# Products that nobody reads in TensorE's waits of the second mixer

## The chip, the cores and the metric

The kernel runs on one core of a Trainium2 chip. The metric is the device time of one execution in microseconds, the median of several runs.

## The reference

One inference step of a two-layer trunk for 256 prompt tokens and 32 sample tokens. The first layer mixes with an mLSTM and a retention, the second with a gated DeltaNet; each is followed by a mixture of 32 experts. The change lies in the kernel's second mixer:

```python
def gdn_scan(q, k, v, beta, g, s0):
    """S_t = e^{g_t}(I - b_t k_t k_t^T) S_{t-1} + b_t k_t v_t^T, o_t = S_t^T q_t, blockwise"""
...
    def step(s, inp):
        qc, kc, vc, bc, gc = inp
        G = jnp.cumsum(gc, axis=-1)
        diff = G[..., :, None] - G[..., None, :]
        gam = jnp.where(lower, jnp.exp(jnp.where(lower, diff, 0.0)), 0.0)
        a = jnp.where(strict, bc[..., :, None] * jnp.einsum('bhid,bhjd->bhij', kc, kc) * gam, 0.0)
        tri = a + eye
        eg = jnp.exp(G)
        u = lax.linalg.triangular_solve(tri, vc * bc[..., None], left_side=True, lower=True, unit_diagonal=True)
        w = lax.linalg.triangular_solve(tri, kc * (bc * eg)[..., None], left_side=True, lower=True, unit_diagonal=True)
        v_new = u - jnp.einsum('bhld,bhde->bhle', w, s)
        o = (jnp.einsum('bhld,bhde->bhle', qc * eg[..., None], s)
             + jnp.einsum('bhij,bhje->bhie', jnp.einsum('bhid,bhjd->bhij', qc, kc) * gam, v_new))
...
```

## The kernel before

The 288 tokens are three tiles: two of 128 prompt tokens and one of 32 sample tokens. In the second mixer the first tile (`t == 0`) is worked together with the sample's 32 tokens, then the second (`t == 1`); the triangular systems are inverted in four levels of 32x32 blocks, then pairs and halves. TensorE, VectorE and ScalarE pass each piece on through two lanes, L0 and L1, of two PSUM banks each; `lane.open` waits until the bank to be filled has been emptied, and `lane.close` announces a filled one. In the second tile, products of the output and gate projections already stand between the steps. After the mixer come the router and the 32 experts, whose weights go through eight slots of 2 MB as these come free.

Of the kernel before, what the change touches and what calls it, by code (L numbers as in the profile page):

```python
# [19 lines left out]
P = 128  # L20
# [106 lines left out]
def trunk(nc, a):  # L127

    with ExitStack() as ctx:
# [26 lines left out]
        def cst(name):  # L156
            o, w = CONST[name]
            return const[:, o:o + w]
# [106 lines left out]
        L0, L1 = lanes  # L265
# [46 lines left out]
        def _(pe):  # L312
# [15 lines left out]
            def idle_products(n, bank=5, src=cst("rot_cos")[:, P:2 * P]):  # L328

                for _ in range(n):  # L330
                    mm(banks[bank][:, 0:P], src, src)

            def norm(idle):
                idle_products(idle, 3)
                for t in range(TILES):
                    hn_dve.wait(pe)
                    flip_half(HN, t, 0, L0)
                    hn_act.wait(pe)
                    flip_half(HN, t, 1, L0)
                ht_dve.wait(pe, 3)  # L340
# [113 lines left out]
            def row_broadcast(n, lane=L0, src=tmp):  # L454


                E["diag_ready"].wait(pe)
                bank = lane.open(pe)
                last = mm(heads4(bank[:n, :])[:, :, :n], ones[:n, :n], src[:n, :, :n])
                lane.close(last)  # L460
# [139 lines left out]

            def layer_c():
                norm(8)
                small_projection(16, 2, 6, beside=range(1))
                for c in range(1, 24):
                    project(c, L1)
                    if c == 4:
                        cumulate(8)
                project_gates(0, 6, range(KT), None)
                E["z_ready"].wait(pe)
                n = P  # L610
                for t in range(2):
                    c = COL[t]
                    if not t:
                        sample_tokens(0)
                    to_tokens(t, range(6))
                    if t:
                        for k in range(5):
                            output_part(0, k)
                    else:
                        sample_tokens(1)  # L620
                        sample_scalars()
                    for i, base in enumerate((0, 4, 8, 12)):
                        E["qkn_ready"].wait(pe)
                        lane = lanes[i % 2]
                        bank = lane.open(pe)
                        for h in range(4):
                            last = flip(bank[:, h * P:h * P + n], TM[:n, base + h, :], n)
                        lane.close(last)
                        if t and not i:
                            extra_free.append((lane.full.sem, lane.full.made))  # L630
                    if t:
                        output_part(0, 5)
                    E["qkT_dve"].wait(pe)
                    E["qkT_act"].wait(pe)
                    last_row(t, 8)
                    if not t:
                        sample_decay()
                    for f in range(2):
                        row_broadcast(n, L0, src=(tmp, Sm)[f])
                    if not t:  # L640
                        sample_flip_qk()
                    gates = None
                    for f in range(2):
                        bank = L0.open(pe)
                        for h in range(4):
                            last = mm(bank[:n, h * P:h * P + n], kT[f][:, h, :n], kT[f][:, h, :n])
                        L0.close(last)
                        if t:
                            output_part(0, 6 + f)
                        else:  # L650
                            gates = project_gates(0, 7, range(4 * f, 4 * f + 4), gates)
                        E["a_ready"].wait(pe)
                        bank = L1.open(pe)
                        for h in range(4):
                            last = flip(bank[:n, h * P:h * P + n], tmp[:n, h, :n], n)
                        L1.close(last)
                    if not t:
                        sample_scores()
                    block_scores(t)
                    for lv in range(4):  # L660
                        if t:
                            gates = project_gates(1, 6, (2 * lv,), gates)
                        else:
                            gates = project_gates(2, 6 + lv // 2, range(4 * (lv % 2), 4 * (lv % 2) + 4), gates)
                        block_level_y(t)
                        if t:
                            gates = project_gates(1, 6, (2 * lv + 1,), gates)
                        elif lv == 0:
                            sample_read_state()
                        block_level_t(t)  # L670
                    gates = None
                    if t:
                        gates = project_gates(1, 7, (0,), gates)
                    pairs_y()
                    E["u_ready"].wait(pe)
                    if t:
                        gates = project_gates(1, 7, (1,), gates)
                    else:
                        sample_new_values()
                    pairs_t()  # L680
                    if t:
                        gates = project_gates(1, 7, (2,), gates)
                    halves_y()
                    if t:
                        gates = project_gates(1, 7, (3,), gates)
                    else:
                        sample_output_scores()
                    halves_t()
                    if not t:
                        sample_state()  # L690
                    for f in range(2):
                        E["tu_ready"].wait(pe)
                    E["state_ready"].wait(pe)
                    for f in range(2):
                        if t:
                            gates = project_gates(1, 7, range(4 + 2 * f, 6 + 2 * f), gates)
                        half(t, f, lambda h: qT[f][:, h, :n], lambda h: kT[f][:, h, :n], 16 + 4 * f, delta=True)
                        if not t:
                            if f:
                                S["yT"].wait(pe)  # L700
                                for p in range(2):
                                    piece_in[p].wait(pe, 16)
                                output_sample(side)
                            else:
                                sample_flip_y()
                    if t:
                        flip_x(2)
                        flip_x(0)
                    for f in range(2):
                        finish_half(t, f)  # L710
                scratch_free.append((L1.full.sem, L1.full.made))
                E["out_taken"].wait(pe)
                E["router_w"].wait(pe)
                router_logits(2)
                router_logits(0)
                y_transposed()
                for p in range(2):
                    w = W[:, p, :].rearrange("p (k n) -> p k n", k=KT)
                    bank = L0.open(pe)
                    for k in range(KT):  # L720
                        last = mm(bank[:, :], zT[:, k, COL[1]:COL[1] + P], w[:, k, :], k == 0, k == KT - 1)
                    L0.close(last)
                    piece_done.append((L0.full.sem, L0.full.made))
# [13 lines left out]
            def sample_scalars():  # L737

                bank = side.open(pe)
                mm(bank[:, 0:8], cst("rep")[:32, :], beta[:32, 16:24])  # L740
                mm(bank[:, 8:16], cst("rep")[:32, :], bcum[:32, 16:24])
                side.close(mm(bank[:, 16:24], ident[:32, 31:32].to_broadcast([32, P]), bcum[:32, 16:24]))
# [43 lines left out]
            def block_level_y(t):  # L786

                E["tu_ready"].wait(pe)
                bank = L0.open(pe)
                for f, h, r_ in blocks():  # L790
                    c = 4 * f + h
                    last = mm(bank[r_, 32 * c:32 * c + 32], AT[f][r_, h, r_], blkT[r_, c, :])
                if not t:
                    for f, h, r_ in heads8():
                        last = mm(own(bank, h, 256 + 32 * f, 32), s_a[r_, 2, f, :], blkT[r_, 8 + f, :])
                L0.close(last)
# [1670 lines left out]
```

## Time and profile before

| | |
|---|---|
| median of 3 runs | 1556.78 us (1554.5 to 1558.46) |
| profiled execution, its own time | 1560.26 us |
| span of the profile | 1558.4 us |
| TensorE busy | 1200.9 us (77%) |
| VectorE busy | 508.1 us (33%) |
| ScalarE busy | 252.0 us (16%) |
| mean granted TensorE clock | 0.882 |
| data moved | 453.85 MB, 291 GB/s in the mean |

Spans are read from the start of the profiled execution. The granted clock is the TensorE clock that the chip's throttle allowed, as a share of full speed (2.4 GHz). The chain of waits is followed back from the last instruction to what released it.

### The profile page before, as it was taken

The page shows a single profiled execution, that of the slowest core. Times are in us where ns is not written, and L with a number is a line of the kernel's source. Part 1 is how long each engine was busy: PE and PEld are TensorE (multiplying, and loading weights), DVE is VectorE, ACT ScalarE, POOL GpSimd, SP SyncE. Part 2 cuts the span into 40 slices and gives each one's busy share as a digit, 9 for nine tenths or more (in the row PEclk, how much of TensorE's full clock was granted, in tenths as well). Part 3 has the DMA queues.
Part 4 walks back from the last instruction along what each step waited for, and adds up shares of the span by engine and source line. Part 5 has one row for each costly group of instructions (what it writes and reads, how often), then busy time and mean ns, then how long its engine had stood idle before and what let it go on. Part 6 is the DMA issues. An engine that isn't in the chain of part 4 may idle for free.

```text
span 1558.4 us, 27514 instructions
## 1 busy us (share of the span) xinstructions
PE 1200.9 (77%) x11632; PEld 781.2 (50%) x11632; DVE 508.1 (33%) x1282; ACT 252.0 (16%) x631; POOL 70.8 (5%) x107
## 2 busy tenths in 40 slices
PE   8998889876776676775899776988867677578665
PEld 6776655643443443443477555555544344344342
DVE  1033444530321322321345745452432232132132
ACT  2122212210100100100321411322110010010011
POOL 2000000100000000000200101111000000000000
PEclk9999898897888988888999888998998789887898
DMA  9742111999999999999634100047799999999995
GB/s 285 162 83 101 61 62 58 405 422 426 426 425 427 426 425 428 425 426 420 178 117 154 56 4 15 1 162 285 297 426 425 428 424 428 426 425 428 426 425 227
DMA packets 61185, 453.85 MB, mean 291 GB/s; under 512 B 5552, under 2 KB 6096, under 8 KB 28352
## 3 DMA queue, kind: packets, MB, share of 16 engines
q1 hardware_dynamic: 59216, 448.35, 71.6%
q0 software_dynamic: 1904, 4.58, 1.2%
q8 instruction: 48, 0.79, 0.2%
q14 instruction: 17, 0.14, 0.0%
HBM read 449.55 MB, written 3.35 MB: 291 GB/s over the span
## 4 chain that ended last, share of the span: by engine, by line
PE 54%; DMA 32%; DVE 8%; issue 3%; ACT 2%; SPq 1%; POOL 0%; DVEq 0%; ACTq 0%; POOLq 0%
PE bank L314 52%; DMA W<-in_moe_w_up 31%; PE bank L317 2%; DVE zT L2052 1%; DMA W<-in_conv_state 1%; DVE HN L1375 1%; SPq L2205 1%; ACT zT L1342 1%; DVE HN L1395 1%; DVE zT L2057 0%; DVE TM L1375 0%; DVE HT L1375 0%; DVE W L1375 0%; DMA X<-in_x_prompt 0%; DVE W L1395 0%
## 5 line engine op out<-in xcount | busy, mean ns | idle before, releaser
L314 PE MATMUL bank<-W,zT 128*32 128x256 f32 (+1 forms) x6336 | 506.6, 450 | 185.6 <-DMA W<-in_moe_w_up 151.8
L314 PEld LDWEIGHTS bank<-W,zT 128*32 128x32 f32 (+1 forms) x6336 | 261.2, 128 | 392.2 <-issue 289.9
L314 PE MATMUL bank<-HT,W 128*128 128x294 f32 x896 | 230.8, 417 | 3.7 <-ACT zT L1121 2.8
L314 PEld LDWEIGHTS bank<-HT,W 128*128 128x128 f32 x896 | 171.2, 193 | 58.7 <-issue 4.6
L2052 DVE TENSOR_TENSOR zT<-zT,bank 64x256 f32<-64x256 f32 x64 | 27.1, 423 | 403.4 <-ACT zT L1342 403.1
L2063 DVE COPY zT<-bank 32x256 f32<-32x256 f32 x128 | 53.3, 417 | 162.5 <-PE bank L314 160.5
L314 PE MATMUL bank<-const,zT 64*128 64x64 f32 (+2 forms) x320 | 46.0, 289 | 69.9 <-DVE zT L2052 68.6
L314 PE MATMUL bank<-zT,HN 128*128 128x128 f32 x768 | 91.1, 278 | 0.3 <-DVE zT L2009 0.3
L314 PEld LDWEIGHTS bank<-zT,HN 128*128 128x128 f32 x768 | 87.3, 192 | 6.8 <-issue 5.8
L1348 ACT COPY zT<-bank 32x256 f32<-32x256 f32 x128 | 46.8, 365 | 270.3 <-PE bank L314 268.7
L314 PE MATMUL bank<-zT,HT 128*128 128x512 f32 (+1 forms) x256 | 76.3, 532 | 16.4 <-DVE zT L2063 16.4
L314 PEld LDWEIGHTS bank<-const,zT 64*128 64x128 f32 (+2 forms) x320 | 36.4, 177 | 101.7 <-DVE zT L2052 77.5
L1342 ACT ACTIVATE zT<-bank 64x256 f32<-64x256 f32 x64 | 24.2, 378 | 388.1 <-PE bank L314 388.1
L314 PEld LDWEIGHTS bank<-zT,HT 128*128 128x128 f32 (+1 forms) x256 | 28.7, 162 | 67.3 <-issue 55.1
L2089 DVE TENSOR_TENSOR X<-X,bank 128x512 f32<-128x512 f32 x64 | 44.0, 688 | 36.4 <-PE bank L314 36.4
L1121 ACT ACTIVATE zT<-bank 128x294 f32<-128x294 f32 x56 | 23.3, 417 | 179.9 <-PE bank L314 179.5
L1333 ACT ACTIVATE zT<-bank,gcol 128x128 f32<-128x128 f32 x64 | 18.3, 369 | 167.8 <-PE bank L314 167.8
L314 PE MATMUL bank<-W 32*32 32x32 f32 (+3 forms) x1368 | 34.1, 209 | 13.3 <-DVEq L1390 9.3
L314 PEld LDWEIGHTS bank<-W 32*32 32x32 f32 (+3 forms) x1368 | 29.6, 120 | 28.2 <-DVEq L1390 17.2
L2276 POOL TENSOR_SCALAR sm<-sm 128x1 f32<-128x1 f32 (+4 forms) x29 | 6.9, 236 | 799.3 <-ACT zT L1062 530.3
L314 PE MATMUL bank<-W,HT 128*32 128x128 f32 (+1 forms) x192 | 38.0, 436 | 1.4 <-DVEq L1390 0.9
L2057 DVE COPY zT<-bank 128x128 f32<-128x128 f32 x64 | 18.6, 291 | 50.5 <-PE bank L314 50.5
(270 smaller groups left out, 967.1 us busy)
## 6 DMA issues: line engine op xcount, KB each, us to landing
W<-in_moe_w_down SPq DMA_DIRECT2D x64, 2048.0 KB, 22.7
W<-in_moe_w_gate SPq DMA_DIRECT2D x62, 2048.0 KB, 18.3
W<-in_moe_w_up SPq DMA_DIRECT2D x62, 2048.0 KB, 22.8
W<-in_ab_w_in SPq DMA_DIRECT2D x8, 2048.0 KB, 15.3
W<-in_c_w_in SPq DMA_DIRECT2D x8, 2048.0 KB, 14.0
W<-in_ab_w_out SPq DMA_DIRECT2D x2, 2048.0 KB, 7.7
TM<-in_moe_w_gate SPq DMA_DIRECT2D x2, 2048.0 KB, 20.6
zT<-in_moe_w_up SPq DMA_DIRECT2D x2, 2048.0 KB, 22.5
```

Source lines behind the costliest of these rows:

```text
L314: return nc.tensor.matmul(out, lhsT, rhs, start=start, stop=stop)
L317: return nc.tensor.transpose(out, src, ident[:n, :n])
L1121: do(nc.scalar.activation(zT[:, c, :], bank[:, 0:COLS], func, scale=scale), lane.taken)
L1333: nc.scalar.activation(xg[:, k, :], banks[1][:, (k - 4) * P:(k - 3) * P], ACT.Copy, scale=gcol[:, 4 + l, k:k + 1]).then_inc(m["xg_act"] if ...
L1342: nc.scalar.activation(sg[u % 2], banks[2 + u % 2][0:2 * BLK, 0:256], ACT.Silu).then_inc(m["silu"], 1)
L1348: ins = nc.scalar.copy(ys[BLK * u:BLK * u + BLK, 256 * c:256 * c + 256], banks[5 + u % 2][BLK * c:BLK * c + BLK, 0:256])
L1375: do(v.tensor_tensor(out, i0, i1, op), event)
L1395: ins = v.scalar_tensor_tensor(out=out[:, h], in0=i0[:, h], scalar=col[:, h:h + 1], in1=i1[:, h], op0=op0, op1=op1)
L2052: v.tensor_tensor(hid[u % 2].rearrange("p s j -> p (s j)"), sg[u % 2], banks[2 + u % 2][2 * BLK:4 * BLK, 0:256], ALU.mult).then_inc(m["hid ...
L2057: v.tensor_copy(hidT[u % 2].rearrange("p j q s -> p (j q s)"), banks[4][:, 0:4 * BLK]).then_inc(m["hiddenT"], 1)
L2063: ins = v.tensor_copy(ys[BLK * u:BLK * u + BLK, 256 * c:256 * c + 256], banks[5 + u % 2][BLK * c:BLK * c + BLK, 0:256])
L2089: v.tensor_tensor(x, x, banks[4 + i][:, :], ALU.add).then_inc(m["added"], 1)
```

## The change

A helper issues n products of 128x128 into the next bank of a lane, without closing it, so that the next real use of the lane writes over them. It is called in the second mixer, in the first tile at all but one of its places; the call ahead of the row broadcasts acts in both tiles.

```diff
--- before.py
+++ after.py
@@ -329,6 +329,13 @@
 
                 for _ in range(n):
                     mm(banks[bank][:, 0:P], src, src)
+
+            def meanwhile(n, lane):
+
+                if n:
+                    bank = lane.open(pe)
+                    for _ in range(n):
+                        mm(bank[:, 0:P], tri_incl, cst("rot_cos")[:, P:2 * P])
 
             def norm(idle):
                 idle_products(idle, 3)
@@ -619,6 +626,7 @@
                     else:
                         sample_tokens(1)
                         sample_scalars()
+                    meanwhile(0 if t else 12, L1)
                     for i, base in enumerate((0, 4, 8, 12)):
                         E["qkn_ready"].wait(pe)
                         lane = lanes[i % 2]
@@ -636,6 +644,7 @@
                     if not t:
                         sample_decay()
                     for f in range(2):
+                        meanwhile(0 if f else 4, L1)
                         row_broadcast(n, L0, src=(tmp, Sm)[f])
                     if not t:
                         sample_flip_qk()
@@ -662,15 +671,19 @@
                             gates = project_gates(1, 6, (2 * lv,), gates)
                         else:
                             gates = project_gates(2, 6 + lv // 2, range(4 * (lv % 2), 4 * (lv % 2) + 4), gates)
+                        meanwhile(0 if t else 2, L1)
                         block_level_y(t)
                         if t:
                             gates = project_gates(1, 6, (2 * lv + 1,), gates)
                         elif lv == 0:
                             sample_read_state()
+                        meanwhile(0 if t else 2, L1)
                         block_level_t(t)
                     gates = None
                     if t:
                         gates = project_gates(1, 7, (0,), gates)
+                    else:
+                        meanwhile(2, L1)
                     pairs_y()
                     E["u_ready"].wait(pe)
                     if t:
@@ -687,7 +700,9 @@
                         sample_output_scores()
                     halves_t()
                     if not t:
+                        meanwhile(8, L1)
                         sample_state()
+                        meanwhile(4, L1)
                     for f in range(2):
                         E["tu_ready"].wait(pe)
                     E["state_ready"].wait(pe)
@@ -702,8 +717,11 @@
                                     piece_in[p].wait(pe, 16)
                                 output_sample(side)
                             else:
+                                meanwhile(6, L1)
                                 sample_flip_y()
-                    if t:
+                    if not t:
+                        meanwhile(16, L1)
+                    else:
                         flip_x(2)
                         flip_x(0)
                     for f in range(2):
```

## Rows read from the trace of the kernel before

**Rows 1.** Windows: length, busy us of PE, PEld, DVE, ACT, POOL; clock, DMA share, GB/s.

```profile
880.00:900.00 20.00, 15.76 (x61) 10.39 (x62) 12.97 (x33) 7.54 (x17) 3.43 (x4) 0.76 0.00 0
...
920.00:940.00 20.00, 13.11 (x382) 10.76 (x383) 9.24 (x21) 3.50 (x11) 0.89 (x2) 0.59 0.01 3
940.00:960.00 20.00, 14.86 (x90) 12.77 (x88) 11.35 (x30) 3.04 (x11) 2.36 (x3) 0.81 0.10 27
960.00:980.00 20.00, 13.35 (x120) 10.70 (x120) 10.83 (x25) 4.75 (x14) 1.21 (x2) 0.83 0.00 1
```

**Rows 2.** Timeline of TensorE: start, us, operation, count, idle before and releaser.

```profile
882.10 3.68 PE L317 MATMUL bank<-const,TM 128*128 128x128 f32 x16 [3.82 <-DVEq L1390]
...
957.29 1.06 PE L314 MATMUL bank<-HN,W 128*128 128x128 f32 x8
...
988.86 1.91 PE L317 MATMUL bank<-const,TM 128*128 128x128 f32 x16
```

**Rows 3.** The page's chain that ended last, share of the span by line.

```profile
PE bank L314 52%; DMA W<-in_moe_w_up 31%; PE bank L317 2%; DVE zT L2052 1%; DMA W<-in_conv_state 1%; DVE HN L1375 1%; SPq L2205 1%; ACT zT L1342 1%; DVE HN L1395 1%; DVE zT L2057 0%; DVE TM L1375 0%; DVE HT L1375 0%; DVE W L1375 0%; DMA X<-in_x_prompt 0%; DVE W L1395 0%
```

## The prediction

> The change acts in the first tile of the second mixer. There the chain of waits runs through TensorE and VectorE in turn, with no transfer in it, and everything behind waits for it. TensorE's granted clock is 0.76, 0.59, 0.81 and 0.83 in four of these stretches of 20 us [rows 1]; as the levels are 0.5 and 1.0, that is 20.2 us of lost full-speed time, so about 40 us are spent at the half level. TensorE is busy 57.1 of these 80 us [rows 1]; if the same share holds at the half level, about 29 us of busy time are run slowly, and at most 14 us could be won. The pair of equal groups shows what it is worth: 16 flips take 3.68 us at the half level and 1.91 us at the full one [rows 2].
>
> The change adds 68 products to this tile and four to the second, and removes nothing. Eight products of this shape take 1.06 us at full speed [rows 2], so the 68 take about 9 us there, and 18 at the half level; TensorE idles 22.9 us in the four stretches [rows 1], 3.82 us of it ahead of the first flips [rows 2]. Most products therefore lie off the path. Those ahead of each level's first product follow directly on the gate projection, and with the odd one that outlasts its wait I count 1 to 2 us on the path.
>
> Not all of the clock comes back: the first products start only when the clock has already fallen, the two per step of the levels are few, and the sixteen before the last flips, 2.1 us at full speed by the same row, may be short for their wait. I take 60% of 14 us, 8 us, less 1.7 us: 6.3 us. The experts that follow are bound by their weights, which make 31% of the chain [rows 3]; their stream starts when the mixer releases slots, so the gain is carried to the end.
>
> The strongest way to the other side is that the clock stays where it is, as the products are too few to lift it, while at the half level more of them outlast their waits: about 3 us more, 1560 us.
>
> I predict 1550.5 us, between 1543 and 1557.5 us, with chances of 0.60 for faster by over 0.3%, 0.36 for within 0.3% and 0.04 for slower by over 0.3%.

## The result and the profile after

With the change the kernel takes 1552.58 us (median of 22 runs, 1547.68 to 1563.07), against 1562.16 us for the kernel before in the same runs (22 runs, 1553.93 to 1566.07). The ratio is 0.9957, with a 95% interval of 0.9944 to 0.9970: faster by 0.43%, or 6.7 us (4.7 to 8.7). The two medians lie further apart, 9.6 us; what follows goes by the ratio and its interval. The profiled execution took 1559.44 us, with a span of 1557.6 us; it is one of the longer of its kernel, so what is compared here is stretches of the traces and not their whole spans.

The windows of the first tile, columns as in [rows 1]:

```profile
880.00:900.00 20.00, 18.67 (x96) 14.36 (x97) 15.02 (x40) 10.30 (x34) 5.85 (x6) 0.86 0.00 0
...
920.00:940.00 20.00, 17.25 (x522) 14.75 (x522) 8.88 (x20) 3.49 (x11) 0.89 (x2) 0.76 0.02 4
940.00:960.00 20.00, 17.12 (x119) 15.48 (x118) 12.03 (x33) 3.03 (x11) 2.35 (x3) 0.91 0.09 27
960.00:980.00 20.00, 16.30 (x154) 13.71 (x154) 11.18 (x26) 4.94 (x15) 1.20 (x2) 0.91 0.00 1
```

The granted clock rose from 0.76, 0.59, 0.81 and 0.83 to 0.86, 0.76, 0.91 and 0.91, and TensorE's idle time in these 80 us fell from 22.9 to 10.7 us. The timeline of TensorE, where the counterparts of [rows 2] stand among the added products (`bank<-const`). L314 is the helper that issues every product, L317 the one that issues every flip, a transposition that TensorE does as a product with the identity:

```profile
881.14 4.98 PE L314 MATMUL bank<-const 128*128 128x128 f32 x24
885.96 2.17 PE L317 MATMUL bank<-const,TM 128*128 128x128 f32 x16
...
938.11 3.78 PE L314 MATMUL bank<-const 128*128 128x128 f32 x16
941.68 2.35 PE L314 MATMUL bank<-gain 128*128 128x256 f32 x6
...
957.47 1.06 PE L314 MATMUL bank<-HN,W 128*128 128x128 f32 x8
...
967.92 3.84 PE L314 MATMUL bank<-const 128*128 128x128 f32 x32
972.84 0.66 PE L317 MATMUL bank<-const,W 128*128 128x128 f32 x4 [1.08 <-DVEq L1408]
...
988.55 1.91 PE L317 MATMUL bank<-const,TM 128*128 128x128 f32 x16
```

Two more rows of the kernel before, for the two waits that are read here beside those of [rows 2]:

```profile
939.46 2.93 PE L314 MATMUL bank<-gain 128*128 128x256 f32 x6 [2.81 <-DVE zT L1375]
...
972.66 1.12 PE L317 MATMUL bank<-const,W 128*128 128x128 f32 x4 [4.85 <-DVEq L1390]
```

The flips that took 3.68 us take 2.17 us. The twelve products ahead of them are listed as x24: a product of two 128x128 f32 tiles is two instructions in these rows, and the twelve took 4.98 us, longer than the 3.82 us that TensorE had waited there [rows 2]. So TensorE no longer idles ahead of the flips, but they wait for the products. The same is seen ahead of the sample's state products at 941.68: eight products take 3.78 us where TensorE had waited 2.81 us. The sixteen at 967.92 take 3.84 us and leave 1.08 us of a wait that was 4.85 us. The chain of waits of the page, by line:

```profile
PE bank L314 50%; DMA W<-in_moe_w_up 34%; PE bank L317 2%; SPq L2223 1%; DVE HT L1393 1%; DVE zT L2070 1%; DVE HN L1393 1%; DVE HN L1413 1%; ACT zT L1360 0%; DVE TM L1393 0%; DVE zT L2075 0%; DMA X<-in_x_prompt 0%; DVE W L1413 0%; DVE W L1393 0%; DVE W L1402 0%
```

It ends as [rows 3] did, in TensorE and the experts' weights.

To compare traces, the second mixer is cut by rows of TensorE's timeline, from the start of the sample's first products to the start of the last output projection: 1061.35 - 869.87 = 191.5 us before, 1060.70 - 872.63 = 188.1 us after. From there to the end it is 497.1 us before and 496.9 us after, so what the mixer wins reaches the end. But 3.4 us are only half of 6.7 us, and two traces are two draws of the clock. That made the questions: is it the clock, where is it won, and where is the rest?

### The profile page after: what moved, and what is told of

Same layout as the page of the kernel before. It is cut to its first block, busy times and chain, and to the rows that moved or that the text cites. A ratio compares the mean times of both kernels' runs of the same rounds, so it can differ in the third digit from the quotient of the medians.

```text
span 1557.6 us, 27802 instructions
## 1 busy us (share of the span) xinstructions
PE 1210.4 (78%) x11776; PEld 793.5 (51%) x11776; DVE 508.0 (33%) x1282; ACT 251.6 (16%) x631; POOL 70.7 (5%) x107
## 4 chain that ended last, share of the span: by engine, by line
PE 52%; DMA 35%; DVE 8%; issue 3%; ACT 2%; SPq 1%; DVEq 0%; POOL 0%; ACTq 0%; POOLq 0%
PE bank L314 50%; DMA W<-in_moe_w_up 34%; PE bank L317 2%; SPq L2223 1%; DVE HT L1393 1%; DVE zT L2070 1%; DVE HN L1393 1%; DVE HN L1413 1%; ACT zT L1360 0%; DVE TM L1393 0%; DVE zT L2075 0%; DMA X<-in_x_prompt 0%; DVE W L1413 0%; DVE W L1393 0%; DVE W L1402 0%
## 5 line engine op out<-in xcount | busy, mean ns | idle before, releaser
L314 PE MATMUL bank<-W,zT 128*32 128x256 f32 (+1 forms) x6336 | 507.8, 450 | 193.4 <-DMA W<-in_moe_w_up 159.1
L314 PEld LDWEIGHTS bank<-W,zT 128*32 128x32 f32 (+1 forms) x6336 | 261.1, 128 | 401.3 <-issue 299.2
L314 PE MATMUL bank<-HT,W 128*128 128x294 f32 x896 | 230.3, 417 | 3.8 <-ACT zT L1139 2.8
L314 PEld LDWEIGHTS bank<-HT,W 128*128 128x128 f32 x896 | 170.9, 192 | 58.7 <-issue 3.5
L314 PE MATMUL bank<-const,zT 64*128 64x64 f32 (+2 forms) x320 | 46.0, 290 | 69.9 <-DVE zT L2070 68.7
L314 PE MATMUL bank<-zT,HN 128*128 128x128 f32 x768 | 91.1, 278 | 0.3 <-DVE zT L2027 0.3
L314 PEld LDWEIGHTS bank<-zT,HN 128*128 128x128 f32 x768 | 87.3, 192 | 6.8 <-issue 5.8
L314 PEld LDWEIGHTS bank<-const,zT 64*128 64x128 f32 (+2 forms) x320 | 36.5, 178 | 101.7 <-DVE zT L2070 77.5
L314 PE MATMUL bank<-zT,HT 128*128 128x512 f32 (+1 forms) x256 | 72.9, 517 | 16.5 <-DVE zT L2081 16.5
L314 PEld LDWEIGHTS bank<-zT,HT 128*128 128x128 f32 (+1 forms) x256 | 27.5, 157 | 64.7 <-issue 52.5
L314 PEld LDWEIGHTS bank<-W 32*32 32x32 f32 (+3 forms) x1368 | 27.4, 116 | 23.1 <-DVEq L1408 14.7
L314 PE MATMUL bank<-W 32*32 32x32 f32 (+3 forms) x1368 | 32.0, 205 | 9.1 <-DVEq L1408 6.1
L314 PE MATMUL bank<-const 128*128 128x128 f32 x228 | 37.9, 325 | 0.1
L314 PE MATMUL bank<-W,HT 128*32 128x128 f32 (+1 forms) x192 | 36.8, 412 | 0.8 <-DVEq L1408 0.8
## 6 DMA issues: line engine op xcount, KB each, us to landing
W<-in_moe_w_up SPq DMA_DIRECT2D x62, 2048.0 KB, 22.9
zT<-in_moe_w_up SPq DMA_DIRECT2D x2, 2048.0 KB, 22.9
```

The source lines that it names most:

```text
L314: return nc.tensor.matmul(out, lhsT, rhs, start=start, stop=stop)
```

## The experiments

Six kernels were timed in two groups, each beside the kernel before on the same chip, then three more executions were traced alone. The edits are shown against the changed kernel.

### One column instead of 128

```diff
-                        mm(bank[:, 0:P], tri_incl, cst("rot_cos")[:, P:2 * P])
+                        mm(bank[:, 0:1], tri_incl, cst("rot_cos")[:, P:P + 1])
```

> Each added product writes one column instead of 128; number, order and places of the instructions stay as in the change. Theory A (the gain is TensorE's clock, held up by the columns streamed in the waits): the clock in the first tile stays as before, 0.80 in the mean from 880 to 980 us, and the ratio to before is 1.000, within 0.998 to 1.002. Rival B (the gain comes from the added instructions as such, by where the following ones come to lie or when they issue): the ratio is that of the change, 0.996, with the clock still low.

Ratio 1.0024 (1.0007 to 1.0042), 3.7 us slower. The window of the whole first tile in this kernel:

```profile
880.00:980.00 100.00, 88.96 (x1447) 74.36 (x1447) 53.26 (x133) 21.43 (x69) 10.31 (x13) 0.76 0.03 7
```

in the kernel before:

```profile
880.00:980.00 100.00, 71.61 (x1334) 55.68 (x1334) 52.80 (x129) 21.56 (x57) 7.89 (x11) 0.78 0.03 7
```

and with the change:

```profile
880.00:980.00 100.00, 86.60 (x1477) 71.31 (x1478) 55.58 (x138) 24.51 (x75) 10.30 (x13) 0.87 0.03 7
```

TensorE is as busy by the rows as with the change, since each product still loads its weights, and the clock is not lifted at all. B has fallen: the instructions as such win nothing. They even cost, as the timeline of this kernel shows:

```profile
880.92 5.28 PE L314 MATMUL bank<-const 128*128 128x1 f32 x24
886.06 3.40 PE L317 MATMUL bank<-const,TM 128*128 128x128 f32 x16
```

Twelve products of one column take 5.28 us, and the flips behind them 3.40 us. The mixer took 194.2 us: 2.7 us over before, 6.1 us over the change. So the columns that the change streams are worth 6.1 us of mixer, and the products cost 2.7 us of it. The expectation of no difference missed this cost. The 100 us of a window start at slightly different points of the mixer from trace to trace; in three later traces of the kernel before they show 0.80 or 0.81, in a second trace of the change 0.89, so the order stands.

### The products of the levels alone

```diff
-                    meanwhile(0 if t else 12, L1)
...
-                        meanwhile(0 if f else 4, L1)
...
-                        meanwhile(8, L1)
...
-                        meanwhile(4, L1)
...
-                                meanwhile(6, L1)
...
-                        meanwhile(16, L1)
```

> Only the products of the four levels and of the pairs are left (18 of 72). Theory A, with the two traces: the stretch from the first to the last level took 29.6 us before and 30.1 us after, as what the clock gives back there is paid by products that stand on the path; so 0.999 to 1.002, and that stretch of 29 to 31 us. Rival C (the levels are where the gain is made, and the two traces show one draw of the clock only): 0.996 to 0.998.

Ratio 1.0026 (1.0007 to 1.0045), 4.1 us slower. C has fallen. The stretch of the levels took 31.0 us, the upper end of what was expected; the mixer took 191.9 us, which doesn't explain the median. This trace was of an execution of 1553.96 us, the shortest of its kernel; a second trace of the same kernel, below, shows more.

### All but the products of the levels

```diff
-                        meanwhile(0 if t else 2, L1)
...
-                        meanwhile(0 if t else 2, L1)
...
-                    else:
-                        meanwhile(2, L1)
```

> The products of the levels and of the pairs are left out, the other 54 stay. Theory A: the gain of the change or a little more, 0.994 to 0.997, most of it ahead of the levels (30.8 to about 29 us) and from the state products to the sample's output flip (11.2 to about 9.9 us). Rival C: most of the gain is gone, 0.998 to 1.000.

Ratio 0.9963 (0.9944 to 0.9981), 5.8 us faster; the mixer took 188.2 us, that of the change. The window of its first tile:

```profile
880.00:980.00 100.00, 82.55 (x1440) 67.99 (x1440) 55.49 (x138) 24.42 (x74) 10.31 (x13) 0.82 0.03 7
```

The mean clock is 0.82 instead of 0.87 and the time is the same: the products of the levels lift the clock and win nothing in sum. Their price is seen in the stretch of the levels, from the block scores to the pairs. This kernel took 29.5 us there at a mean clock of 0.71. With the 18 products at one column it took 30.6 us at 0.72; with 128 columns, as in the change, 29.4 us at 0.88. Read so, they cost 1.1 us and the lifted clock gave it back. These are single traces, and four traces of before range over 1.0 us in this stretch, so the split is likely and not shown; that the lifted clock didn't shorten the stretch is.

### The changed kernel again

> The changed kernel itself once more, beside the others, for a second trace of it. The first pair of traces shows the tile and all behind it shorter by 3.5 us, while the medians differ by 9.6 us and the ratio gives 6.7 us. Theory A: ratio 0.994 to 0.997, and this trace shows the first tile shorter by 3 to 8 us, as the clock falls at other places from one execution to the next. Rival D (half of the gain arises outside the second mixer): the tile is shorter by 3 to 4 us again, and the rest shows in another stretch.

Ratio 0.9972 (0.9953 to 0.9992), 4.4 us faster. The mixer took 188.3 us and the tile 107.7 us, as in the first trace (107.3 us). The 3.4 us are not a chance draw of the changed kernel.

### The kernel before again

> The kernel before itself, for a second trace of it. The mixer, from the sample's first products to the last output projection, took 191.5 us in the one trace of before and 188.1, 188.2 and 188.3 us in the three that have the products outside the levels. Ratio 1.000 by every theory. If the mixer takes 191 to 192 us again, the products win 3 to 3.5 us there, and what the medians show beyond that is not of the mixer. Rival D (the first trace of before was a lucky draw of the clock, and the mixer's typical length is that of the medians): 194 to 198 us.

Ratio 1.0012 (0.9997 to 1.0028). The mixer took 191.4 us. Nor was the first trace of before a lucky one.

### The products at the tile's start alone

```diff
-                        meanwhile(0 if t else 2, L1)
...
-                        meanwhile(0 if t else 2, L1)
...
-                        meanwhile(2, L1)
...
-                        meanwhile(8, L1)
...
-                        meanwhile(4, L1)
...
-                                meanwhile(6, L1)
...
-                        meanwhile(16, L1)
```

> Only the products ahead of the levels are left: 12 before the first flips, 4 before each pair's first row broadcast (16 in the first tile, 4 in the second). Theory A with the traces: from the sample's scalars to the block scores 26.1 us become 24.2, the rest of the tile is as before, the mixer takes about 189.6 us and the ratio is 0.9985, within 0.997 to 1.000. Rival E (the start sets the clock of all that follows in the tile): nearly the gain of the whole change, mixer 188.5 us or less, ratio 0.995 to 0.997.

Ratio 1.0030 (1.0010 to 1.0050), 4.7 us slower: both theories missed. From the scalars to the block scores it took 24.2 us, as A had it. But the first tile as a whole took 110.2 us, as before (110.0 to 110.3): what was won at its start was lost behind it, where the levels took 30.1 us and the stretch from the state to the last flips 27.9 us. And the mixer took 196.6 us, 5 us over before, which lies in the second tile. TensorE's timeline there:

```profile
1024.28 0.69 PE L314 MATMUL bank<-W 32*32 32x32 f32 x47
1026.55 0.18 PE L314 MATMUL bank<-W 32*32 32x32 f32 x1 [1.58 <-issue]
...
1029.99 2.07 PE L314 MATMUL bank<-W,HT 128*128 128x512 f32 x2
...
1034.71 3.75 PE L314 MATMUL bank<-W,HT 128*128 128x512 f32 x4 [0.76 <-DVEq L1399]
```

and its windows:

```profile
1024.00:1028.00 4.00, 2.15 (x51) 0.89 (x50) 1.32 (x4) 3.38 (x7) 0.97 (x4) 1.00 0.86 356
1028.00:1032.00 4.00, 3.79 (x19) 2.17 (x19) 0.95 (x3) 0.00 (x0) 0.49 (x1) 0.55 0.02 8
1032.00:1036.00 4.00, 3.24 (x19) 2.57 (x19) 0.83 (x2) 0.00 (x0) 0.00 (x0) 0.50 0.00 0
1036.00:1040.00 4.00, 4.00 (x18) 2.45 (x17) 0.47 (x1) 0.00 (x0) 0.00 (x0) 0.67 0.00 0
```

A gap of 1.58 us in which TensorE waited for nothing that the profile shows, among 32x32 products, then a clock of 0.5 for some ten microseconds: from the first 64x64 product of the second tile, at 1028.21, to its last flips, at 1061.92, it took 33.7 us, against 29.6 us in the first trace of before.

### Two more traces of before, one more of the levels alone

> The kernel before, for a third trace. Theory A (the products win 3.3 us in the first tile and nothing else): the mixer takes 191 to 192 us again. Theory F (the clock also falls in the second tile in a part of the executions of before): the mixer takes 194 to 197 us, with the clock at 0.5 somewhere between the second tile's levels and its last output projection. One more trace of this size can't rule F out, it can only show it.

> The kernel before, for a fourth trace: 191 to 192 us of mixer by theory A, 194 to 197 us in a part of the traces by theory F.

> The levels' products alone, for a second trace: the first one had a mixer of 191.9 us, 0.4 us over before, while the ratio says 4.0 us. By theory F the mixer takes 194 to 197 us here; by theory A about 192 us, and what the median shows lies elsewhere.

The mixers of before took 192.1 and 191.2 us, with the clock at 1.00 from 976 to 1048 us in both. In one of them, and in the second trace of before, a gap of 0.95 and 0.76 us without a releaser stood in the levels of the second tile, and the clock didn't fall behind it. That of the levels alone took 195.6 us, and its windows show the same fall as the start alone:

```profile
1020.00:1024.00 4.00, 2.78 (x19) 1.42 (x18) 1.48 (x4) 1.78 (x4) 1.47 (x4) 0.88 0.45 188
1024.00:1028.00 4.00, 3.24 (x18) 2.28 (x18) 0.83 (x2) 0.00 (x0) 0.00 (x0) 0.50 0.00 0
1028.00:1032.00 4.00, 4.00 (x9) 2.05 (x8) 0.00 (x0) 0.00 (x0) 0.00 (x0) 0.50 0.02 4
```

So a fall of the clock in the second tile was seen in two of three traces of the two kernels that have only a part of the products, and in none of four traces of before. Where it is seen, it is as long as these kernels are slower; how often it happens in the executions that weren't traced is open. It doesn't account for what the change wins.

The lengths of the stretches in all traces, in us, each the difference of two starts in TensorE's timeline (the sample's first products, some 7 us, lead the mixer and have no column; "flips" are those of the first tile's start, "last flips" those at its end, "64x64" the first products of the pairs, "state" the tile's own products behind the wait for its state):

```
                    scalars  flips to  levels,    64x64 to  state to   last flips  second     mixer
                    to       block     pairs      state     last       to second   tile
                    flips    scores               flips     flips      tile
before (4 traces)   5.2-5.3  20.8      28.9-29.9  13.1      26.4-27.8  7.5-7.8     81.1-81.8  191.2-192.1
one column          6.5      20.6      30.6       13.6      27.9       7.6         80.5       194.2
start alone         6.1      18.0      30.1       13.1      27.9       7.6         86.5       196.6
levels alone, 1st   5.2      20.8      31.0       13.1      28.2       6.3         80.3       191.9
levels alone, 2nd   5.5      19.4      31.5       13.1      26.4       7.7         85.3       195.6
all but the levels  6.5      17.9      29.5       13.1      26.5       7.1         80.8       188.2
the change, 1st     6.2      18.0      29.4       13.1      26.4       7.1         80.8       188.1
the change, 2nd     6.5      17.9      29.7       13.1      26.4       7.1         80.6       188.3
```

The change wins 2.9 us from the flips to the block scores and pays 1.2 us ahead of them; the last flips of the tile give 0.6 us, and the stretch from the state on at most a few tenths in the mean. The second tile is some 0.6 us shorter, but it is so with one column (80.5 us) and in one trace of the levels alone (80.3 us) too, so this part isn't shown to come from the lifted clock. The stretch from the flips to the block scores shows the clock most plainly. Its length follows its mean clock in all eleven traces: 20.6 to 20.8 us at 0.82 to 0.84, 19.4 us at 0.89 (the levels alone, second trace, with no product added there), 17.9 to 18.0 us at 1.00.

## Why the prediction came out right, and where a term of it was off

Forecast were 1550.5 us and a gain of 6.3 us; measured were 1552.58 us and 6.7 us by the ratio (4.7 to 8.7), in a second group 4.4 us (1.2 to 7.3). The forecast started from 1556.78 us for the kernel before, which beside the change took 1562.16 us: that the two times lie within 2.1 us is in part chance. In what follows "the mixer" is the second mixer from the sample's first products to the last output projection, the flips are the transpositions on TensorE, and the levels are the four steps by which the triangular systems are inverted in 32x32 blocks.

**The cause: the clock, lifted by the added products of 128 columns.** The forecast was that TensorE spends much of the first tile at the half level of its clock, and that products in its waits lift it. This is what happened, and it is the main cause of the gain: with each added product cut to one column, all else equal, the clock from 880 to 980 us stayed at 0.76 (0.78 to 0.81 in four traces of before, 0.87 and 0.89 with the change) and the kernel was 0.24% slower than before instead of 0.43% faster, or 0.28% in the same group of runs; the mixer took 194.2 us instead of 188.1 us. The clock shows in the 16 flips at the tile's start, which fell from 3.68 to 2.17 us, and in the stretch from them to the block scores, which took 20.8 us at a mean clock of 0.82 before and 17.9 to 18.0 us at 1.00 with the twelve products ahead. The Trainium skill says on the page "TensorE: Matmul & The Clock Gate", in Part 1, that the default state is throttled and activity releases the throttle. It names two states of that throttle, 1.2 and 2.4 GHz. The trace agrees on the two: windows of four microseconds away from a transition stand at 0.50 or 1.00.

**What the products cost: 2.7 us of the mixer, not 1.7 us.** The step that was mis-sized is the price of a product. The prediction took a row with x8 for eight products and made 9 us of all 68 at full speed. A product of two 128x128 f32 tiles is two instructions in the rows: twelve products are listed as x24, and sixteen, x32, took 3.84 us, 0.24 us each. All 68 therefore take 16 us at full speed, not 9 us. The twelve at the start took 4.98 us at the half level, in a wait of 3.82 us, and pushed the flips back by 1 us. The one-column products, which lift no clock, show the cost by itself: the mixer grew from 191.5 to 194.2 us. In the first tile alone, where all but four of them stand, it was 3.5 us (110.2 to 113.7 us); the second tile was shorter in that trace, which isn't explained. This is one trace.

**What the clock gives back: 6 us of mixer, where 8 us were forecast.** The mixer went from 194.2 us with one column to 188.1 us with 128. The forecast's ceiling of 14 us took all of TensorE's busy time at the half level to lie on the path, and no row stood behind its 60%. The forecast that the clock would come back only in part was right, and so were two of its reasons: the first twelve start when the clock has already fallen, and the products of the levels are too few. In the changed kernel the clock still stands at 0.52 from 916 to 920 us. Without the products of the levels the mixer took the same 188.2 us, at a clock of 0.82 instead of 0.87. There the products pay for themselves at best: the levels took 29.5 us without them at a mean clock of 0.71, 29.4 us with them at 0.88, 30.6 us with them at one column and 0.72, and 31.0 and 31.5 us at 0.89 and 0.91 in the kernel that has these products alone. How their cost and the clock's gain divide is not shown, as four traces of before range over 1.0 us there. That the sixteen before the last flips may be short for their wait holds, but by little: not 2.1 us, as forecast, but 3.84 us of the 4.85 us are filled. Their stretch wins 0.6 us, and the clock falls only behind them.

**The sum.** Six back less 2.7 makes 3.4 us in the mixer, shown by four traces of before (191.2 to 192.1 us) against three with the products outside the levels (188.1 to 188.3 us). Of these, 2.8 us lie in the first tile (110.2 to 107.4 us), where the one-column kernel took 113.7 us; 0.6 us lie in the second tile, which is as short in kernels that win nothing. The ratios say 6.7, 4.4 and, without the levels' products, 5.8 us. The time behind the mixer is the same within 0.7 us in all seven of these traces (496.4 to 497.1 us). The time ahead of it, in code that the change doesn't touch, ranges from 866.7 to 872.7 us and is not shorter with the change. So the remaining 1 to 3 us are seen in no trace. A kernel that was a copy of before came out 0.12% slower (-0.03% to +0.28%), which is 1.9 us, so part of it may be the scatter of such comparisons. It stays open. That the forecast's 6.3 us came so near the 6.7 us owes something to this: in the traces both terms were off, and their difference, 3.4 us, is half of what was forecast.

**To the end.** That the gain of the mixer is kept through the experts is what the traces show: the part behind the mixer kept its length, 496.4 to 497.1 us.

**The other side.** The way to slower, products that don't lift the clock and outlast their waits, was a real one: it is what the one-column kernel does, at +3.7 us, where 3 us were forecast for such a way. Another way was not foreseen. With only the 18 products of the levels and pairs the kernel was 0.26% slower, with only those at the tile's start 0.30%. In one trace of each, the clock fell to 0.5 at the end of the second tile's levels, where it stayed at 1.00 in all four traces of before: from there to the tile's last flips it took 33.7 and 34.5 us, instead of 29.1 to 29.6 us. The other trace of the 18 products alone shows no fall, and a mixer of 191.9 us. In each fall a gap of 1.6 or 0.8 us, in which TensorE waited for nothing in the profile, stood right ahead. The gap alone doesn't decide it: in two traces of before, gaps of 0.76 and 0.95 us stood in the same levels, some 5 us ahead of their end, and no fall followed. That its place, moved by added instructions, decides is argued and not shown. With the products of the start alone the first tile also won nothing, 110.2 us: the 1.9 us won ahead of the levels were lost behind them.

## What to carry to other kernels

Products in TensorE's waits pay where the path runs through TensorE right behind the wait, as in the 16 flips here, and cost where they outlast the wait at the half clock. Price them at the clock that they will meet and by a row of the same product, and count how many instructions a product makes in that row. Then judge them by the length of the stretch, not by the mean clock: in the levels it rose from 0.71 to 0.88 and the stretch kept its length, 29.5 and 29.4 us. And a part of a set of such products can be slower than none: both parts that left out the products behind the levels were, by 0.26% and 0.30%.

## What the runs showed of the hardware

- The same busy time came with two different clocks. With one column each, TensorE was busy 88.96 of 100 us and the granted clock was 0.76; with 128 columns 86.60 us and 0.87. The time that such a product occupies TensorE hardly depends on its columns here: twelve took 5.28 us with one column and 4.98 us with 128, at a mean clock of 0.50 and 0.55.
- In and around the stretches of 32x32 products TensorE shows gaps of up to 1.7 us with no releaser, 1.7 to 6.7 us in sum over the mixer, at places that move with the number of instructions ahead of them and from one execution to the next.
- The unchanged code ahead of the mixer took 863.7 to 872.7 us over eleven traces. The spans of one trace per kernel would have told nothing of a change of 0.4%. The mixers of four traces of before agreed within 0.9 us, those of two traces of the change within 0.2 us.
